# Sines and cosines of a state-space mixer made beside an MLP, its coefficients beside an input projection

### Which function is being tuned?

```python
x = x + g2 * sqrelu_mlp(hl2, w_mlp1[i], w_mlp2[i])        # end of the first block
...
proj = rms_norm(h, norm_mix_g[i]) @ w_in[i]               # second input projection
yc = conformer_conv_group(conv_a, conv_gate, ...)         # depthwise, 31 taps
...
def s5_group(u, lam_re, lam_im, log_dt, b_re, b_im, c_re, c_im, d, glu_w):
    lam = lax.complex(lam_re, lam_im)
    dt = jnp.exp(log_dt)[:, None]
    lam_bar = jnp.exp(lam * dt)
    b_bar = ((lam_bar - 1.0) / lam)[..., None] * b
    bu = jnp.einsum("blgh,gph->blgp", uf, b_bar)
    _, states = lax.associative_scan(combine, (lam_bar, bu), axis=1)
    y = jnp.real(jnp.einsum("blgp,ghp->blgh", states, c)) + d * uf
    z = gelu(y)
    return z * sigmoid(z @ glu_w)
```

### What does the change do?

The phases and their sines are computed beside the first layer of the first block's MLP, one of 32 units for every two tiles, and stored to a DRAM tensor of 8 groups. The coefficients of the state-space layer are computed beside the second input projection, in portions after VectorE's splits. Its C matrices are loaded in 16 pieces by GpSimd's queue. The set-up stage is gone. In local_mixers_stage a transfer brings each group's sines and cosines back, and VectorE makes the diagonal matrices of the first group. Layers that have work beside them are written out instead of looped.

```diff
-def s5_setup_stage(core, s5):
...
+class TurnsBeside(Beside):
+    layers = 1
...
+    def issue(self, pool):
+        for u in range(PAIRS):
+            pool.wait_ge(self.done["trig"], u + 1)
+            pool.dma_start(self.saved[u // 4, :, u % 4], self.trig[:, u % 2]).then_inc(self.kept[u % 2], 16)
...
+    def scalar(self, act, turns):
+        n, small = turns[0], self.core.small
+        u = n // 2
+        if n % 2 == 0 and 0 <= u < PAIRS:
+            if u == 0:
+                act.wait_ge(self.done["rate"], 1)
+            if u >= 2:
+                act.wait_ge(self.kept[u % 2], 16 * (u // 2))
+            turn = self.turn[:, u:u + 1]
+            act.activation(self.trig[:, u % 2, 0, :], self.core.cst["iota"], ACT.Identity, scale=turn,
+                           bias=small[:, ZERO_COL:ZERO_COL + 1])
+            act.activation(self.trig[:, u % 2, 1, :], self.core.cst["iota"], ACT.Identity, scale=turn,
+                           bias=small[:, QUARTER_COL:QUARTER_COL + 1]).then_inc(self.done["phases"], 1)
+        if n % 2 == 1 and 0 <= u < PAIRS:
+            act.wait_ge(self.done["phase"], u + 1)
+            act.activation(self.trig[:, u % 2], self.trig[:, u % 2], ACT.Sin, scale=TWO_PI).then_inc(self.done["trig"], 1)
...
+        if n % 2 == 1 and u < PAIRS:
+            self.make_phase(dve, u)
+
+    def make_phase(self, dve, u):
+        done = self.done
+        dve.wait_ge(done["phases"], u + 1)
...
+        phases, (first, second) = self.trig[:, u % 2], self.whole
+        dve.tensor_scalar(first, phases[:, 0], MAGIC, -MAGIC, ALU.add, ALU.add)
+        dve.tensor_scalar(second, phases[:, 1], MAGIC, -MAGIC, ALU.add, ALU.add).then_inc(done["step"], 1)
+        dve.wait_ge(done["step"], u + 5)
+        dve.tensor_tensor(phases[:, 0], phases[:, 0], first, ALU.subtract)
+        dve.tensor_tensor(phases[:, 1], phases[:, 1], second, ALU.subtract).then_inc(done["phase"], 1)
...
+class MixerSetup(Beside):
+    PART_A, PART_B = (2 * SLOTS, 10 * SLOTS), (12 * SLOTS, 22 * SLOTS)
+    COLUMNS_A, COLUMNS_B = 8400, 26000
...
+    def scalar(self, act, turns):
+        s = self.done
+        if 1 in turns:
+            act.wait_ge(s["loaded"], 16)
+            act.activation(self.dt[:], self.rep[:, 2, :], ACT.Exp).then_inc(s["dt"], 1)
+        if 10 in turns:
+            act.wait_ge(s["rate"], 2)
+            act.activation(self.s5.r[:], self.s5.r[:], ACT.Exp)
+            act.activation(self.e[:], self.e[:], ACT.Exp).then_inc(s["exp"], 1)
+            act.wait_ge(s["bounded"], 1)
+            act.activation(self.trig[:], self.trig[:], ACT.Sin).then_inc(s["sine"], 1)
+
+    def after_split(self, dve, q):
...
+        if a <= q < b:
+            while self.spent * (b - a) < (q + 1 - a) * self.COLUMNS_A:
+                self.spent += next(self.first, self.COLUMNS_A)
...
+        if c <= q < d:
+            while self.spent * (d - c) < (q + 1 - c) * self.COLUMNS_B:
+                self.spent += next(self.second, self.COLUMNS_B)
...
 def local_mixers_stage(core, s5, proj, conv):
...
+            @block.sync
+            def _(sp):
+                for f in range(HT):
+                    if f >= 2:
+                        sp.wait_ge(s["out_c"], f - 1)
+                        sp.wait_ge(s["out_s"], f - 1)
+                    sp.dma_start(trig[:, f % 2], core.trig_saved[f]).then_inc(trig_landed[f % 2], 16)
...
-                make_turns(0)
-                make_diag(0)
+                make_diag(1)
                 for f in range(HT):
-                    act.wait_ge(s["phase"], f + 1)
-                    act.activation(trig[:, f % 2], trig[:, f % 2], ACT.Sin, scale=TWO_PI).then_inc(s["trig"], 1)
-                    if f + 1 < HT:
-                        make_turns(f + 1)
                     if f:
                         take_conv(f - 1)
-                    if f + 1 < HT:
+                    if 1 <= f < HT - 1:
                         make_diag(f + 1)
...
+                for k in range(CONV31):
+                    dve.tensor_scalar(diag[:, 0, k, :], core.cst["ident"], core.prm["conv_w"][:, k:k + 1], None,
+                                      ALU.mult).then_inc(s["first_diag"], 1)
...
-                    if f + 1 < HT:
-                        make_phase(f + 1)
```

More of the change, by code:

```diff
@@ L63 @@
 TWO_PI = 6.283185
+MAGIC = 12582912.0
 PARAM_COLS = dict(
@@ L137, in __init__ @@
         self.small = self.sb("small", [P, 4])
+        self.trig_saved = nc.dram_tensor("trig_saved", (HT, P, 4, 2, T), F32, kind="Internal").ap()
         self.mod = self.sb("mod", [P, 6 * KD, 2])
@@ L949, in sine_steps @@
     step(dve.tensor_scalar(k, x, 1 / (2 * math.pi), magic, ALU.mult, ALU.add))
+    yield 700
     step(dve.tensor_scalar(k, k, -magic, None, ALU.add))
+    yield 700
     step(dve.scalar_tensor_tensor(x, k, -c1, x, ALU.mult, ALU.add))
+    yield 1200
     step(dve.scalar_tensor_tensor(x, k, -c2, x, ALU.mult, ALU.add))
+    yield 1200
     dve.tensor_scalar(x, x, 3.1415925, -3.1415925, ALU.min, ALU.max).then_inc(bound_done, 1)
+    yield 700
 COS0, COS1, COS_N, SIN_N, SIN0, SIN1 = range(6)
@@ L1048, in _ @@
                     step(dve.tensor_scalar(x, ps[0:64, 0, 0:T], bias, freq, ALU.add, ALU.mult))
-                    sine_steps(core, dve, x, k, s["bounded"])
+                    for _ in sine_steps(core, dve, x, k, s["bounded"]):
+                        pass
                 for o in range(2):
@@ L1500, in first_block @@
                     for c in range(chunks)]
-            linear_stage(core, "mlp", [Layer("w_mlp1", MLP_TILES, [parts], finish=squared_relu, steps=2), *down],
-                         ("w_in_2", 0))
+            with ExitStack() as beside:
+                turns = TurnsBeside(core, lambda name, shape: beside.enter_context(nc.sbuf_tensor(name, shape, F32)),
+                                    core.trig_saved)
+                linear_stage(core, "mlp", [Layer("w_mlp1", MLP_TILES, [parts], finish=squared_relu, steps=2), *down],
+                             ("w_in_2", 0), beside=turns)
@@ L1594, with __init__, first_scalar, after_tile @@
-MAGIC = 12582912.0
+class TurnsBeside(Beside):
+    layers = 1
+    def __init__(self, core, sb, trig_saved):
+        self.core, self.saved = core, trig_saved
+        self.trig = sb("turn_trig", [P, 2, 2, T])
+        self.whole = core.params[:, 0:T], sb("turn_whole", [P, T])[:]
+        self.dt, self.turn = core.params[:, T:T + PAIRS], core.params[:, T + PAIRS:T + 2 * PAIRS]
+        self.done = {n: core.sem(f"turn_{n}") for n in ("dt", "rate", "step", "phases", "phase", "trig")}
+        self.kept = [core.sem(f"turn_saved{n}") for n in range(2)]
+    def issue(self, pool):
+        for u in range(PAIRS):
+            pool.wait_ge(self.done["trig"], u + 1)
+            pool.dma_start(self.saved[u // 4, :, u % 4], self.trig[:, u % 2]).then_inc(self.kept[u % 2], 16)
+        for kept in self.kept:
+            pool.wait_ge(kept, 16 * PAIRS // 2)
+    def first_scalar(self, act):
+        act.activation(self.dt, self.core.prm["log_dt"], ACT.Exp).then_inc(self.done["dt"], 1)
+    def scalar(self, act, turns):
[14 more added lines that the diff above has]
+            act.activation(self.trig[:, u % 2], self.trig[:, u % 2], ACT.Sin, scale=TWO_PI).then_inc(self.done["trig"], 1)
+    def after_tile(self, dve, n):
+        done, turn, whole = self.done, self.turn, self.whole[1][:, 0:PAIRS]
+        if n == 0:
+            dve.wait_ge(done["dt"], 1)
+            dve.tensor_tensor(turn, self.core.prm["lam_im"], self.dt, ALU.mult).then_inc(done["step"], 1)
+            dve.wait_ge(done["step"], 1)
+            dve.tensor_scalar(turn, turn, 1 / (2 * math.pi), None, ALU.mult).then_inc(done["step"], 1)
+            dve.wait_ge(done["step"], 2)
+            dve.tensor_scalar(whole, turn, MAGIC, None, ALU.add).then_inc(done["step"], 1)
+            dve.wait_ge(done["step"], 3)
+            dve.tensor_scalar(whole, whole, -MAGIC, None, ALU.add).then_inc(done["step"], 1)
+            dve.wait_ge(done["step"], 4)
+            dve.tensor_tensor(turn, turn, whole, ALU.subtract).then_inc(done["rate"], 1)
+        u = n // 2
+        if n % 2 == 1 and u < PAIRS:
[3 more added lines that the diff above has]
+        dve.wait_ge(done["phases"], u + 1)
+        if u:
+            dve.wait_ge(done["phase"], u)
+        else:
+            dve.wait_ge(done["rate"], 1)
+        phases, (first, second) = self.trig[:, u % 2], self.whole
[4 more added lines that the diff above has]
+        dve.tensor_tensor(phases[:, 1], phases[:, 1], second, ALU.subtract).then_inc(done["phase"], 1)
@@ new lines, with __init__, issue, first_scalar @@
+class MixerSetup(Beside):
+    PART_A, PART_B = (2 * SLOTS, 10 * SLOTS), (12 * SLOTS, 22 * SLOTS)
+    COLUMNS_A, COLUMNS_B = 8400, 26000
+    ROWS = 16
+    def __init__(self, core, s5, sb):
+        self.core, self.s5 = core, s5
+        self.done = {n: core.sem(f"s5_{n}") for n in ("loaded", "c_loaded", "cleared", "dt", "rate", "exp", "bounded", "sine")}
+        W = HT * 64
```

(141 more changed lines are left out.)

### What did one profiled run look like?

How to read it: one execution, slowest core, us unless ns; L and a number is a source line. 1 busy time by engine, 2 the same in 40 slices (tenths; PEclk the granted TensorE clock), 3 DMA queues, 4 the chain that set the end, 5 groups by cost and what they waited for, 6 DMA issues and landing times. The chain is left out here.

```text
span 4408.1 us, 67179 instructions
## 1 busy us (share of the span) xinstructions
PE 3929.2 (89%) x21628; PEld 3230.7 (73%) x21628; DVE 2812.7 (64%) x5152; ACT 2086.3 (47%) x3815; POOL 172.7 (4%) x192
## 2 busy tenths in 40 slices
PE   6799968668999999858788999998889999999998
PEld 0466744557888888747577778877678888888887
DVE  0653445677777667669676556688776666666667
ACT  0442320234555555548544434444765555555554
POOL 3011100000000000002101000000000000000000
PEclk9899979888999999979898999899999999999999
DMA  9686710025666666430154545465246666666665
GB/s 335 233 302 242 263 60 0 1 91 149 190 190 187 189 190 186 140 106 1 39 180 144 167 138 154 152 188 180 77 137 205 205 204 187 189 187 189 189 188 161
DMA packets 203369, 717.71 MB, mean 163 GB/s; under 512 B 30263, under 2 KB 30296, under 8 KB 202456
## 3 DMA queue, kind: packets, MB, share of 16 engines
q1 hardware_dynamic: 181240, 633.41, 46.1%
q0 software_dynamic: 21984, 82.41, 5.2%
HBM read 707.35 MB, written 8.39 MB: 162 GB/s over the span
## 5 line engine op out<-in xcount | busy, mean ns | idle before, releaser
L202 DVE TENSOR_TENSOR weights_lo<-ring,weights_hi 128x512 fp32r<-128x512 f32 x2240 | 1522.6, 690 | 1025.3 <-ACT weights_hi L195 1011.3
L195 ACT ACTIVATE weights_hi<-ring 128x512 fp32r<-128x512 f32 x2240 | 1401.3, 631 | 1405.2 <-PE ps L793 1340.6
L793 PE MATMUL ps<-expert_parts,weights_hi 128*128 128x512 f32 x4224 | 1465.6, 394 | 34.5 <-DVE weights_lo L202 27.0
L793 PE MATMUL ps<-expert_parts,weights_lo 128*128 128x256 f32 x4224 | 1140.8, 280 | 0.0
L793 PEld LDWEIGHTS ps<-expert_parts,weights_hi 128*128 128x128 f32 x4224 | 780.1, 188 | 205.6 <-issue 36.5
L793 PEld LDWEIGHTS ps<-expert_parts,weights_lo 128*128 128x128 f32 x4224 | 796.6, 189 | 20.4
L793 PE MATMUL ps<-mlp_parts,weights_hi 128*128 128x512 f32 x1024 | 353.6, 394 | 16.0 <-PEq L552 16.0
L793 PE MATMUL ps<-hidden,weights_hi 128*128 128x512 f32 x1024 | 351.2, 392 | 0.0
L793 PE MATMUL ps<-att_parts,weights_hi 128*128 128x512 f32 x768 | 271.0, 400 | 29.6 <-DVE att_parts L751 28.1
L793 PE MATMUL ps<-h_parts,weights_hi 128*128 128x512 f32 x704 | 268.9, 409 | 10.0 <-DVE weights_lo L202 10.0
L793 PE MATMUL ps<-mlp_parts,weights_lo 128*128 128x256 f32 x1024 | 276.9, 281 | 0.0
(11 more groups left out here) (440 smaller groups left out, 4859.0 us busy)
## 6 DMA issues: line engine op xcount, KB each, us to landing
ring<-in_w_mlp SPq DMA_DIRECT2D x256, 512.0 KB, 3.6
ring<-in_w_u SPq DMA_DIRECT2D x256, 512.0 KB, 4.2
ring<-in_w_v_tab SPq DMA_DIRECT2D x256, 512.0 KB, 3.7
ada_ring<-in_w_ada POOLq DMA_DIRECT2D x124, 512.0 KB, 6.3
ring<-in_w_mix SPq DMA_DIRECT2D x88, 512.0 KB, 5.4
ada_ring<-in_w_ada SPq DMA_DIRECT2D x68, 512.0 KB, 5.3
ring<-in_w_out SPq DMA_DIRECT2D x64, 512.0 KB, 3.7
ring<-in_w_in SPq DMA_DIRECT2D x48, 512.0 KB, 3.7
```

What stands on the lines that cost most here:

```text
L195: act.activation(core.hi[:, g % SLOTS], core.ring[:, slot, at:at + QUARTER], ACT.Copy).then_inc(core.rounded, 1)
L202: dve.tensor_tensor(core.lo[:, g % SLOTS], core.ring[:, slot, at:at + QUARTER], core.hi[:, g % SLOTS].bitcast(F32), ALU.subtract).then_inc ...
L793: mm = pe.matmul(out, part[:, g % SLOTS, k, :], moving, start=at == 0 and part is core.hi, stop=last and part is core.hi)
```

### What were the times without the change?

| quantity | value |
|---|---|
| median of 3 runs | 4411.68 us (4409.64 to 4418.65) |
| the profiled execution's own time | 4409.94 us |
| its span | 4408.1 us |
| TensorE matmul busy | 3929.2 us (89%) |
| TensorE weight load busy | 3230.7 us (73%) |
| VectorE busy | 2812.7 us (64%) |
| ScalarE busy | 2086.3 us (47%) |
| GpSimd busy | 172.7 us (4%) |
| DMA | 717.71 MB, mean 163 GB/s |

### What was predicted before the run?

TensorE was taken to bound the MLP, with nothing overlapped in the state-space stretch. Gains of 71 us less costs of 27 (MLP stall) and 7 (projection) made 37 us faster: 4374 us, range 4346 to 4400.

### What happened to the run time?

The kernel needs nearly the same time, 0.33% less.

The changed kernel takes 4398.41 us (median of 7 runs, 4390.18 to 4404.65) against 4411.68 us before (7 runs). The ratio is 0.9967, with a 95% interval of 0.9956 to 0.9978, so the kernel is faster clear of the noise, by 0.3%. The forecast was 4374 us with a range of 4346 to 4400: the time is just inside the range, but the gain is about a third of the one forecast.

The account below looks back on a forecast made before the run.

Parts of the forecast that it names:

- The mixers: State-space stretch after the set-up: forecast 37 us shorter, from gains before the first rotation, in the loop and at the end.
- the set-up stage as 34 us removed from the path: Ahead of the mixers: the set-up, 35 us with TensorE idle, leaves the path, a gain of 34 us.
- a cost of 7 us in the projection: Second input projection: 31 us of VectorE work beside 24 tiles, bunched, with table loads within the Sigmoid layer, cost 7 us.
- 10 at the start: Before the first rotation: phases (8 us) and sine go, VectorE makes 31 first taps; 19 us shrink to about 9.
- 23 in the loop: Mixers' loop: a group falls from 20.2 us to TensorE's 16.9, giving back 3.3 us x 7 = 23.
- 4 at the end: End of the mixers: some 4 us gained.
- TensorE would become the bound: Mixers' loop: TensorE needs 16.9 us a group at full clock, above VectorE's 14.4 and ScalarE's about 12.5.
- The stall in the MLP: First MLP layer: ScalarE stands before its Sine for VectorE's phases; TensorE stalls 0.85 us in each of 32 pairs, 27 us.

### Why the forecast gain of 37 us came out at 13

**What set the outcome.** The mixers became 37.9 us shorter (182.9 to 145.0 us) and the coefficients' own stretch 12.3 us shorter. The MLP's first layer gave back 29.8 us and the projection 5.6 us. The main cause of the missing gain is that 22 us of coefficient arithmetic still stood alone behind the projection. With nothing changed but the count that hands out this work, so that it really lies beside the projection, that stretch fell from 22.0 to 1.2 us, the projection grew by 5.1 us and the kernel took 4384.0 us, 14.5 us less by the medians, 16.3 by the profiled spans and 11 by the ratios to the kernel before. That is about half to two thirds of the missing 24 us.

**The step that failed: the set-up stage as 34 us removed from the path.** The prediction took the whole stage as gone, for a cost of 7 us in the projection. The placement was not followed through the loops. The portions wait for quarter numbers 48 to 87, while each of the projection's three layers of 8 tiles counts its own quarters from 0 to 31. Only the first portion, planned for quarters 8 to 39, met its numbers; the second, of 21 us, was made behind the last tile. So 12 us were removed, not 34. These 22 us are nearly as much as the difference between 37 and 13, but the placement that the prediction had in mind would not have brought all of them back: with the count put right the kernel was 25 us faster than the one before it on that chip (4384.0 against 4409.0) and not 37. Of the 12 us that still lack, 3.7 are the projection (10.7 us longer than before, for the 7 allowed), 2.6 the MLP's first layer and 1.2 the rest of the MLP. The mixers gave 2.5 more than forecast. What is left is not tied to a stage.

**The mixers: right in sum, by luck in part.** The forecast was 37 us less: 10 at the start, 23 in the loop, 4 at the end. The start shrank by 9.3 us (17.8 to 8.5 before the first rotation). Before, ScalarE stood on the path: 4.0 us of phases (1961.29 to 1965.24), not the 8 that the prediction took off, then the first taps and 1.90 us of sine.

```profile
1965.24 12.01 ACT L1643 ACTIVATE mix_diag<-consts,small,params 128x128 f32<-128x128 f32 x31
```

Now VectorE makes these 31 taps in 6.15 us, 0.2 us each as assumed, after 2.4 us of other work. This exchange gave 3.4 us; with the 5.9 us of phases and sine that makes the 9.3. In the loop the forecast was that TensorE would become the bound at 16.9 us a group instead of 20.2. That held for the last four of the seven intervals between groups, 16.5 us each (the rotations of two neighbouring groups start at 2069.71 and 2086.23 us), and VectorE then waits for TensorE. The first three went at VectorE's pace, 13.9 to 14.8 us. So the seven together became 29.7 us shorter (138.9 to 109.2), not 23. What follows the last of them became 1.0 us longer (26.2 to 27.2), where 4 us less had been forecast, as TensorE was behind by then. These waits are from the mixers' stretch, of the kernel before (VectorE's, TensorE's) and of the changed one (VectorE's); the last is a single wait at the end:

```profile
DVE mix_p L1737 <- ACT mix_trig L1656: 15.2, 7, 4.9
PE ps L1698 <- ACT mix_diag L1643: 13.7, 4, 4.8
...
DVE mix_oc L1869 <- PE ps L1807: 10.7, 6, 2.2
DVE proj L1841 <- PE ps L1807: 7.5, 1, 7.5
```

The wait for ScalarE's sines is gone. Of TensorE's wait for taps 2.1 us are left, for VectorE's first ones.

**The stall in the MLP: right in cause and size.** The forecast was that ScalarE stands for the phases in every second tile and TensorE then misses a split by 0.85 us, 27 us in all. Measured: 31 waits of up to 3.3 us on ScalarE, 32 of up to 0.9 us on TensorE, and 29.8 us more for the layer. In one such pair TensorE began its next matmul 1.07 us after the last one where 0.23 us is usual, so 0.84 us were lost. With each sine made one tile later and all work kept, the layer took 358.2 instead of 386.8 us and the kernel 4368.5 us instead of 4398.4. So it was the wait that cost and not the work. The Trainium skill (PSUM — Partial Sum Buffer, Engine vs sequencer instructions) says that the queue of ScalarE is strictly first in, first out; the trace agrees, as the roundings that fell due during the 3.27 us wait were not taken ahead of it but made in one burst of four, 2.18 us, behind the sine.

**The projection: right within 1.4 us, but with another load than assumed.** The 7 us were meant for all of the coefficients. Measured were 5.6 us with only the first portion beside it, and 10.7 us (155.1 against 144.4) with both. So this term was too small for what it was meant to cover. The first 5.6 us lie almost wholly in two places where one engine stands for another. In tile 1, counted from 0, VectorE waits 4.20 us for the first exponential, which ScalarE makes only after that tile's roundings, and TensorE then waits 1.64 us for a split. In tile 10 ScalarE turns from Sigmoid to Exp, Sine and back. Its timeline in the changed kernel:

```profile
1887.26 0.42 ACT L2345 ACTIVATE in_sums<-in_sums 128x256 f32<-128x256 f32 x1 [0.82 <-DVE in_sums L765]
1887.69 1.28 ACT L1628 ACT_TABLE_LOAD   x1
1888.99 0.23 ACT L1628 ACTIVATE s_r<-s_r 128x32 f32<-128x32 f32 x1
1889.12 0.61 ACT L1629 ACTIVATE s_e<-s_e 128x512 f32<-128x512 f32 x1
1889.76 1.28 ACT L1631 ACT_TABLE_LOAD   x1
1891.05 1.06 ACT L1631 ACTIVATE s_trig<-s_trig 128x1024 f32<-128x1024 f32 x1
1892.01 2.17 ACT L197 ACTIVATE weights_hi<-ring 128x512 fp32r<-128x512 f32 x4
```

The next rounding comes 4.3 us after the sigmoid ended, and TensorE then waits for a split, 2.43 us in one piece. Its granted clock, 1.00 before, was 0.51 (the lower of its two levels, 1.2 GHz) over the 3.2 us after this wait, in which its matmuls took longer too, and then 1.00 again; over the wait in tile 1 it stayed at 1.00. The two waits are 4.1 us together. Of the 5.1 us that the second portion added in its place, 2.16 are a wait of TensorE behind the 3.35 us reciprocal. What the small pieces of the C matrices among the weight loads add was not tried.

With both losses taken away the kernel took 4347.3 us, 62 us below the 4409.0 of the kernel before on that chip. That is more than the forecast 37, since the stall is then gone too.

### What carries over to other kernels?

Work that is moved beside another stage is off the path only if the place where it is handed out is really reached: follow the counter through every loop and layer, and look in the trace for what the clean-up behind the stage still does. Engines with idle time took much more work at little cost (43 us on ScalarE and 35 us on VectorE for 1.2 us), but not a wait: put the consumer of another engine's result one round later, so that the result is there when the turn comes. A long piece is not free either: TensorE waited 2.16 us behind the 3.35 us reciprocal. A stall of about 0.9 us in every pair of tiles took back 29 of the 50 us that the mixers and the coefficients had gained.

### What was not expected of the hardware?

ScalarE's change of function cost little more than the load of its table. The Trainium skill (ScalarE: Activation LUTs, What ACT_TABLE_LOAD costs) gives 1283 ns for the load and about 2.66 us for each switch with its drain. The trace agrees with the load, 1.28 us, and not with the rest: the sigmoid ends at 1887.68 us, the load begins at 1887.69 and the next function at 1888.99, so this switch, in tile 10 of the projection, took 1.3 us, and the next one as long (1889.73 to 1891.05).

TensorE's clock was low when the mixers began, and it cost little. After 22 us in which TensorE multiplied nothing, the granted clock was 0.50, the lower of its two levels (1.2 GHz), over the first 6 us of the mixers, and 0.90 over the next 6. With the gap cut to 1.2 us the same two stretches had 0.70 and 0.73. In both kernels VectorE worked through its 31 taps without a pause until the first rotation, 8.5 us after the mixers began, so a faster TensorE could not start it earlier. The whole mixer stretch took 145.0 us with the long gap and 143.4 with the short one.
